# Causal mask of differential attention as a minimum on VectorE over the exponentials, with scores three tiles ahead

**Profiler page.** The page is one execution under the profiler, slowest core; times in us unless marked ns, Lnnn a source line. Parts: engine busy times, 40 slices in busy tenths (PEclk is TensorE's granted clock), DMA queues, the critical chain, the costliest instruction groups (busy, mean ns, idle before and its releaser), DMA issues.

```text
span 2271.3 us, 45877 instructions; the slowest of 8 cores (2249.9 to 2271.3 us)
## 1 busy us (share of the span) xinstructions
PE 1972.0 (87%) x15842; PEld 1231.2 (54%) x15842; DVE 931.2 (41%) x1849; ACT 1019.0 (45%) x1705; POOL 493.1 (22%) x766
## 2 busy tenths in 40 slices
PE   3688889974999999999999999699958599999996
PEld 3566667652666666666667666244424244444442
DVE  4776666654444444444444442212215112121215
ACT  4655555540666666666666667111114221212133
POOL 5534444441010000000000000233210232323230
PEclk9999998887999999999999999799979799999999
DMA  9600320003010110101010000444333622222002
GB/s 241 145 2 2 30 20 11 2 2 40 2 16 2 16 14 4 16 2 16 2 16 2 2 2 2 37 40 41 32 84 111 120 38 38 38 38 38 1 29 121
DMA packets 98813, 80.17 MB, mean 35 GB/s; under 512 B 71352, under 2 KB 80440, under 8 KB 98584
## 3 DMA queue, kind: packets, MB, share of 16 engines
q0 software_dynamic: 87824, 40.33, 15.1%
q1 hardware_dynamic: 10768, 36.91, 5.0%
HBM read 109.15 MB, written 8.39 MB: 52 GB/s over the span
## 4 chain that ended last, share of the span: by engine, by line
PE 62%; DVE 16%; issue 9%; ACT 5%; DMA 5%; POOL 2%; DVEq 1%; ACTq 0%; SPq 0%; POOLq 0%
PE psum L1331 10%; PE psum L1137 10%; PE psum L1320 10%; PE psum L900 9%; PE psum L919 9%; PE psum L940 4%; PE psum L932 4%; DVE big L684 2%; PE psum L1209 2%; ACT big L992 1%; DMA big<-w_in 1%; DMA big<-xl 1%; DVE big L1030 1%; PE psum L513 1%; PE psum L903 1%
## 5 line engine op out<-in xcount | busy, mean ns | idle before, releaser
L992 ACT ACTIVATE big<-psum 128x1024 bf16<-128x1024 f32 (+3 forms) x640 | 550.9, 895 | 283.4 <-PE psum L903 154.1
L900 PE MATMUL psum<-big 128*128 128x512 bf16 (+3 forms) x1280 | 353.8, 347 | 35.8 <-ACT big L992 27.7
L919 PE MATMUL psum<-big 128*128 128x129 bf16 x4352 | 351.6, 220 | 1.0 <-DVE big L1015 0.6
L919 PEld LDWEIGHTS psum<-big 128*128 128x128 bf16 x4352 | 288.2, 98 | 105.6 <-issue 3.4
L1320 PE MATMUL psum<-big 128*128 128x512 bf16 x1024 | 223.0, 381 | 20.2 <-DMA big<-w 20.2
L1331 PE MATMUL psum<-big 128*128 128x512 bf16 x1024 | 225.1, 381 | 17.5 <-POOL big L1304 8.8
L1137 PE MATMUL psum<-big 128*128 128x512 bf16 x1024 | 226.4, 383 | 12.4 <-DMA big<-w_in 12.4
L1360 DVE TENSOR_TENSOR big<-psum,big 128x512 f32<-128x512 f32 x128 | 87.0, 689 | 356.7 <-PE psum L1331 356.7
L1342 ACT ACTIVATE big<-psum 128x512 f32<-128x512 f32 x128 | 76.4, 597 | 338.8 <-PE psum L1320 334.8
L940 PE MATMUL psum<-big 128*128 128x512 bf16 x768 | 183.0, 381 | 32.2 <-DMA big<-w_in 30.8
L1320 PEld LDWEIGHTS psum<-big 128*128 128x128 bf16 x1024 | 100.4, 98 | 142.0 <-issue 22.3
(11 more groups left out here) (154 smaller groups left out, 2517.2 us busy)
## 6 DMA issues: line engine op xcount, KB each, us to landing
big<-xl SPq DMA_DIRECT2D x48, 512.0 KB, 8.6
big<-w POOLq DMA_DIRECT2D x8, 2048.0 KB, 13.9
big<-w_in POOLq DMA_DIRECT2D x48, 256.0 KB, 5.8
out<-big SPq DMA_DIRECT2D x16, 512.0 KB, 2.6
big<-w_in POOLq DMA_DIRECT2D x8, 512.0 KB, 14.7
big<-vb SPq DMA_DIRECT2D x5, 512.0 KB, 6.3
big<-w_a POOLq DMA_DIRECT2D x8, 256.0 KB, 6.3
big<-w_m POOLq DMA_DIRECT2D x8, 256.0 KB, 6.9
```

The source lines that it names most:

```text
L900: ins = e.matmul(bk[:, c0:512], lhsT=KTx[:, i * 128:(i + 1) * 128], rhs=QTx[:, m * 512 + c0:(m + 1) * 512], start=True, stop=True)
L919: ins = e.matmul(oreg(a, u), lhsT=Pb[T % 3][:, a, u * 128:(u + 1) * 128], rhs=Vg[:, i, 0:129], start=(i == 0 and (u == 0 or (u == 3 and a ...
L992: t_e.on(e.activation(out=Pb[T % 3][:, :, c0:512], in_=psum[:, 2 * (T % 2):2 * (T % 2) + 2, c0:512], func=AF.Exp, scale=0.125))
```

**Timings so far.**

| what | us |
|---|---|
| time, median of 3 runs | 2269.94 (2268.83 to 2474.05) |
| profiled execution | 2272.42 |
| its span, slowest core | 2271.3 |
| TensorE busy | 1972.0 (87%) |
| VectorE busy | 931.2 (41%) |
| ScalarE busy | 1019.0 (45%) |
| exponentials (L992), 640 of them | 550.9 |
| score products (L900), 1280 | 353.8 |
| products with the values (L919), 4352 | 351.6 |
| mask products (L903), 512 | 101.8 |
| projections (L940 and L932) | 183.0 and 125.8 |

**Task.**

```python
def one_block(args):
    qb, start = args
    qpos = start + jnp.arange(Q_BLOCK)
    dist = qpos[:, None] - key_pos[None, :]
    causal = dist >= 0
    bias = -slopes[:, None, None] * dist.astype(f32)
    s = jnp.einsum('bhmqd,bhmkd->bhmqk', qb, k) + bias[None, :, None]
    s = jnp.where(causal, s, -jnp.inf)
    p = jax.nn.softmax(s, axis=-1)
    a = p[:, :, 0] - lam_full * p[:, :, 1]
    return jnp.einsum('bhqk,bhkd->bhqd', a, vf)
```

**Modification.** On heads 1 to 7 the mask product is left out, and VectorE takes the minimum of the exponentials' 128 diagonal columns (both maps, 256 elements a partition) and a tile that holds 0 where the mask is and 3.0e38 elsewhere. That tile is made once, in a constant's buffer that is free during the attention. The products with the values of a masked tile wait for the minimum, not for the exponential. Scores are issued three tiles ahead and not two, still with two PSUM buffers for them; the exponentials have four buffers and not three, so the fourth lies in the same free constant. GpSimd's loads of the position rows of the queries are issued in the same order, each by a wait on the scores that were the last to read the block.

```diff
@@ -774,6 +774,7 @@
     QTa = TA.take([128, S // 2], BF16)
     QTb = TA.take([128, S // 2], BF16)
     Pb = [TA.take([128, 2, 512], BF16) for _ in range(3)]
+    Pb.append(gbcB[:, 0:512].bitcast(BF16).rearrange("p (a q) -> p a q", a=2))
     maskb = TA.take([128, 2, 128], BF16)
     Wd = [[TA.take([128, 8, 128], BF16) for _ in range(3)] for _ in range(2)]
     Oe = TA.take([128, 8, 129], F32)
@@ -794,6 +795,8 @@
     t_kv = sig('t_kv')
     t_s = sig('t_s')
     t_e = sig('t_e')
+    t_mk = sig('t_mk')
+    minb = gbcB[:, 512:640].bitcast(BF16).rearrange("p (r q) -> p r q", r=2)
     t_av = sig('t_av')
     t_oc = sig('t_oc')
     t_sq = sig('t_sq')
@@ -864,13 +867,19 @@
         for m in range(4):
             load_qaug(0, m)
         load_wd(1)
-        for h in range(7):
-            for m in range(4):
-                if m == 3 and h + 2 < 8:
-                    e.wait_ge(t_pj.h, NTH[(h, 'v', 7)] + 1)
-                    load_wd(h + 2)
-                e.wait_ge(t_s.h, 80 * h + (8, 24, 48, 80)[m])
-                load_qaug(h + 1, m)
+        for T in range(640):
+            h, m, i = tile_of(T)
+            n = T % 80
+            if n == 46 and h + 2 < 8:
+                e.wait_ge(t_pj.h, NTH[(h, 'v', 7)] + 1)
+                load_wd(h + 2)
+            if n - 1 in END and T >= 8:
+                if h + 1 < 8:
+                    e.wait_ge(t_s.h, T)
+                    load_qaug(h + 1, m - 1)
+            if n == 0 and h:
+                e.wait_ge(t_s.h, T)
+                load_qaug(h, 3)
 
     def attn_pe(e):
         def post2(hm, last):
@@ -899,7 +908,7 @@
                 bk = bank(2 * (T % 2) + a)
                 ins = e.matmul(bk[:, c0:512], lhsT=KTx[:, i * 128:(i + 1) * 128], rhs=QTx[:, m * 512 + c0:(m + 1) * 512],
                                start=True, stop=True)
-                if general:
+                if general and h == 0:
                     ins = e.matmul(bk[:, c0:c0 + 128], lhsT=identb, rhs=maskb[:, i % 2, :], start=False, stop=True,
                                    skip_group_check=True)
             t_s.on(ins)
@@ -908,6 +917,10 @@
             h, m, i = tile_of(T)
             c0 = col0(m, i)
             hm = 4 * h + m
+            if i >= 8 * m and h:
+                e.wait_ge(t_mk.h, 32 * (h - 1) + i + 1)
+            else:
+                e.wait_ge(t_e.h, T + 1)
             if i == 0 and hm:
                 e.wait_ge(t_oc.h, 3 * hm - 1)
             if i % 4 == 0 and i // 8 == m:
@@ -916,7 +929,7 @@
                 for a in range(2):
                     if i == 0 and hm and u == 3 and a == 0:
                         e.wait_ge(t_oc.h, 3 * hm)
-                    ins = e.matmul(oreg(a, u), lhsT=Pb[T % 3][:, a, u * 128:(u + 1) * 128], rhs=Vg[:, i, 0:129],
+                    ins = e.matmul(oreg(a, u), lhsT=Pb[T % 4][:, a, u * 128:(u + 1) * 128], rhs=Vg[:, i, 0:129],
                                    start=(i == 0 and (u == 0 or (u == 3 and a == 0))), stop=(i == 8 * m + 2 * u + 1),
                                    skip_group_check=True)
             t_av.on(ins)
@@ -949,6 +962,7 @@
         e.wait_ge(t_kv.h, EVAC[ORDER[9]])
         scores(0)
         scores(1)
+        scores(2)
         last = None
         for T in range(640):
             h, n = T // 80, T % 80
@@ -960,9 +974,8 @@
                     e.wait_ge(t_at.h, 4 * h + (8, 16, 32, 56).index(n))
                 project(blk, 7)
                 last = blk
-            if T + 2 < 640:
-                scores(T + 2)
-            e.wait_ge(t_e.h, T + 1)
+            if T + 3 < 640:
+                scores(T + 3)
             products(T)
             if n == 6 and h:
                 post2(4 * h - 1, last)
@@ -987,9 +1000,9 @@
                 if n in (12, 28, 52):
                     closing(4 * h + (12, 28, 52).index(n))
                 e.wait_ge(t_s.h, T + 1)
-                if T >= 3:
-                    e.wait_ge(t_av.h, T - 2)
-                t_e.on(e.activation(out=Pb[T % 3][:, :, c0:512], in_=psum[:, 2 * (T % 2):2 * (T % 2) + 2, c0:512],
+                if T >= 4:
+                    e.wait_ge(t_av.h, T - 3)
+                t_e.on(e.activation(out=Pb[T % 4][:, :, c0:512], in_=psum[:, 2 * (T % 2):2 * (T % 2) + 2, c0:512],
                                     func=AF.Exp, scale=0.125))
         closing(31)
 
@@ -1062,11 +1075,22 @@
 
         for n, blk in enumerate(ORDER[0:10]):
             evacuate(blk, UPBANK[n])
+        e.wait_ge(mask_ld.h, 16)
+        c = v_self.on(e.tensor_scalar(out=minb, in0=maskb, scalar1=1.0, scalar2=0.0, op0=ALU.add, op1=ALU.max))
+        e.wait_ge(v_self.h, c)
+        c = v_self.on(e.tensor_scalar(out=minb, in0=minb, scalar1=3.0e38, scalar2=None, op0=ALU.mult))
+        e.wait_ge(v_self.h, c)
         part = None
         for T in range(640):
             h, n = T // 80, T % 80
             if slot(h, n):
                 evacuate(slot(h, n), 7)
+            _, m, i = tile_of(T)
+            if i >= 8 * m and h:
+                c0 = col0(m, i)
+                e.wait_ge(t_e.h, T + 1)
+                t_mk.on(e.tensor_tensor(out=Pb[T % 4][:, :, c0:c0 + 128], in0=Pb[T % 4][:, :, c0:c0 + 128],
+                                        in1=minb[:, i % 2, :].unsqueeze(1).broadcast_to([128, 2, 128]), op=ALU.min))
             if n in (8, 24, 48) or (n == 0 and h):
                 hm = 4 * h + (0, 8, 24, 48).index(n) - 1
                 part = close_b(hm, part)
```

**After the run.** The edit cost 8.1% of the run time.

The changed kernel took 2454.88 us, median of 4 runs, beside 2270.82 us for the kernel before in the same series: a ratio of 1.0808, 95% interval 1.0783 to 1.0832. That is 184 us more; 2307 us was forecast. One of the four runs of each kernel was in a slower state, with one die at a lower clock, and counts in the medians but not in the ratio.

What follows compares the result with a forecast made beforehand. TensorE was taken to bound the kernel where the change acts. From 2270 us, 25 for mask products and 28 for the third tile ahead came off, 90 for minimum waits came on: 2307 us, range 2258 to 2345.

Steps and rivals of the forecast that it cites:

- The gain of the third tile ahead: During projections, a third tile ahead gives ScalarE a tile more of work: 3.5 us saved a head, 28 us in all.
- The small waits for ScalarE among full tiles: Groups of four full tiles with projection take 5.4 us where parts add to 5.2; TensorE waits 0.69 us at closings.
- The clock: TensorE taken as busy 124 of every 130 us at full clock from 690 to 1080 us; no clock term.
- The wait for the minimum: Masked tiles, seven heads: products wait for VectorE's minimum, 14 us a head, 98 us if nothing hides it; taken as 90.
- The mask products: On TensorE, 448 of the 512 mask products go, about 0.055 us each, saving 25 us.
- The route to the other side: Stalls for the minimum fall largely on TensorE's existing waits for ScalarE, cost 30 us, and the time ends at 2247 us.

**Why the prediction was wrong.**

The main cause of the measured 184 us is the place of two things in the order of their engines: ScalarE's closing of a query block, a pair of short instructions that wait for VectorE's sums of the finished block, and VectorE's minima. With the closing one tile later, the changed kernel took 2362.9 us and not 2454.9; with the minima of three tiles ahead of VectorE's casts on top of that, 2272.4 us, beside 2266.8 for the kernel before.

- **The gain of the third tile ahead, put at 28 us: this step failed, and in sign.** With the look-ahead alone the kernel took 2389.2 us beside 2266.2, 123 us more: TensorE's idle time in the attention grew by 83 us (41 to 124), and the lower clock cost 43 us (busy 855.5 us, and 812.8 with the same products at full clock). The step counted what ScalarE would gain during a projection. It did not ask which wait of TensorE moves with the issue. There are still only two PSUM buffers for scores, so a score pair waits for the exponential two tiles before it. Three ahead, that wait stands one tile earlier in TensorE's order, and at tiles 12, 28 and 52 of a head this puts it ahead of the projection that had covered it. The exponential in question stands behind the closing, which waits for VectorE's sums: 0.97 us of wait became 3.39 us, and TensorE's waits for ScalarE over the attention went from 27.7 us in the kernel before to 98.6 us in the changed one. With the closing one tile later the look-ahead alone took 2265.6 us.
- **The small waits for ScalarE among full tiles, taken as recoverable.** They were not recovered: with the look-ahead and the later closing the waits for ScalarE were 36.5 us, against 27.7 in the kernel before, and the time was the same within its interval.
- **The clock, taken as full all through, so that it had no term in the sum: this failed too.** The granted clock over the attention was 0.94 and not 1.00. With the same products at full clock, in the kernel with the later closing and the early minima, TensorE was busy 794.3 us in the attention; in the changed kernel 847.6 us, so the clock cost about 53 us. The look-ahead alone had 0.94, the minimum alone 0.97, and with both orders mended it was 1.00 again: the clock followed the waits. The Trainium skill (TensorE: Matmul & The Clock Gate, section "What's actually happening") has TensorE's clock at 1.2 or 2.4 GHz according to how busy TensorE has been; the trace agrees, with stretches at 0.50 and 1.00 in the attention and the fall to 0.50 within a wait of 3.39 us.
- **The wait for the minimum, put at 98 us and taken as 90: right.** TensorE waited 94.0 us for minima, 1.77 us behind the casts of a projection of keys, where 1.7 was forecast. At a projection of values the wait was 1.14 us where 1.2 was forecast, and at the first tiles of head 1 the waits were 2.33, 1.12 and 1.98 us, 5.4 where about 6 was forecast. The reason was right as well, the order behind the casts and the closing of the block before: with the minima ahead of the casts, 23.0 us were left. With the minimum alone TensorE's idle time grew by 89 us (41 to 130), but the clock came on top here as well, 28 us (busy 821.9 against 794.3), so that this half cost 92 us with the mask products already taken off. The Trainium skill (PSUM — Partial Sum Buffer, section "Engine vs sequencer instructions") calls the queues of ScalarE and VectorE strict FIFO; the trace agrees, with a minimum of 0.286 us held back while VectorE idled 2.14 us for a projection.
- **The mask products, put at 25 us: near.** TensorE was busy 816.8 us in the attention before and 794.3 us in the kernel without the 448 products and at full clock, 22 us less. Beside the look-ahead with the later closing (812.8 us), which has the mask products, it is 19 us.

Put together: 153 us of new idle time (41 to 194 us), 53 us of clock and 22 us of mask products saved make the 184 us. The three are cut from the same windows and must add up, so this divides the loss and does not prove it. The forecast had 90 - 25 - 28. Its direction came out, since the waits for minima outweigh the mask products; its range ended at 2345 us, 110 us short. The route to the other side that it gave, stalls hidden behind waits for ScalarE, did not happen: the minimum alone cost 92 us. That route was put at 2247 us, below the forecast's own range, which began at 2258.

The minimum does not pay even in its better place. It saves 22 us of products, but TensorE's idle time is 66.5 us there (860.8 - 794.3) against 41.2, so 25 us are spent, most of them on waits for minima at a head's first tiles. Whether an order exists in which those go as well was not tried.

**What to carry to other kernels.**

Before issuing work further ahead, ask what each wait of the issuing engine moves across: with as many PSUM buffers as before the wait for a free one only comes earlier, and a wait that a long piece of work had covered can end up ahead of it. Work that is moved to another engine costs its place in that engine's order and not its own length: a minimum of 0.29 us cost 1.8 us behind casts that waited for a projection, and up to 2.3 us behind the closing of the block before. And on a kernel bound by TensorE, new idle time can cost more than its length: here 53 us of lower clock on 153 us of it. It need not, though: with both orders mended TensorE was idle 67 us, in waits of at most 2.5 us, and the clock stayed at 1.00.

**What was not expected of the hardware.**

The clock fell with waits that are short against the whole. The minimum alone had no wait over 2.7 us in its attention, TensorE was busy 821.9 of 952 us there, and the granted clock still averaged 0.97. It fell for instance at a head's first tiles, where a wait of 2.63 us and one of 1.11 us end 2 us apart (at 795.40 and 797.45 us; the clock is at 0.50 from 798 to 800 us). At the projections of masked tiles before that, with waits of 1.76 and 1.14 us at 701.68 and 707.66 us, it stayed at 1.00. The kernel before, busy 816.8 of 858 us, was at 1.00 by the same view. A single fall to 0.50 stretched the projection behind it from 1.95 to 3.62 us.

The minimum itself was quicker than thought, 0.286 us where 0.3 to 0.45 was taken from a 512-element operation with f32 input at 0.69 us. In proportion, 256 such elements would have taken 0.35 us, so this operation ran at a higher rate. The Trainium skill (VectorE: DVE Perf Modes, section "The perf-mode tier table (the rule you actually need)") has an operation on two tensors run in a mode of twice the rate with bf16 in SBUF and of the single rate with fp32; the trace fits that, with 256 bf16 elements in 0.286 us, but no run here had the same minimum in f32.
